# Weight tiles of a decoder block are loaded at most 15 places ahead of their use

## The chip, the cores and the metric

The kernel runs on all 8 cores of one Trainium2 chip. Each core computes 128 of the 1024 output rows and loads every weight for itself; nothing is exchanged between cores. The time of a run is the device time of the slowest core in microseconds (us).

## What is computed

One layer of a hybrid decoder trunk on x (1 x 1024 x 1024, float32), then a last RMSNorm:

```python
h = _rmsnorm(x, attn_norm_w[l])
(hq, hf, hi, hg, sq, sk, sv, dq, dk, dv, gate_logits) = _split_cols(h @ w_in[l])
y_a = hgrn2_mixer(...) @ w_hgrn_out[l]          # gated linear recurrence
y_b = stick_breaking_mixer(...) @ w_sb_out[l]   # stick-breaking attention
y_c = diff_attention_mixer(...) @ w_diff_out[l] # differential attention with a bias by distance
x = x + ((g_a * y_a + g_b * y_b + g_c * y_c) @ w_out[l])
x = x + conv_glu_ffn(_rmsnorm(x, ffn_norm_w[l]), w_up, conv_w, conv_b, w_down)
```

## The kernel before

**Weights and units.** All weights are cut into 150 units of 512 KB (128 x 1024 float32), numbered in the order of their use (list UNITS). Units 0 to 63 belong to the input projection, of which 40 to 63 are the gate columns. Units 64 to 75 are the three branch projections (groups named "y" in the code, two groups of four products to a unit), 76 to 83 the output projection ("out"), 84 to 149 the MLP: 44 "up" units and 22 "down" units, mostly up, up, down. Units 92, 95 and 98 are the first three downs.

**One order for all engines.** A Python list, ORDER, holds every step of the program; each engine walks the same list and issues its own part of each step, in order. TensorE's part of ("mm", g, part) is one product of group g. A unit counts as used when its last product is done; TensorE then raises the signal done (or down_ps), which used_wait(engine, n) waits for.

**Loads.** SyncE issues every load from one in-order queue (load_unit, L735 to L759). There are 31 places of 512 KB for raw units in SBUF: raw (9), raw_w (8), raw_k (8), raw_v (2) and raw_a (4); the last four sets come free as earlier stages end. make_places plans which place a unit gets (PLACES) and the step of ORDER at which it may be issued (ISSUED_AT). load_unit waits until the earlier holder of the place is used, and until the unit 12 before it has landed. By that plan units 64 to 77 are issued when the unit 17 before them is used, and from unit 78 on the distance grows, to 27 for units 93 to 102 and 33 or 34 for units 109 to 149. Between the units the same queue carries other loads: the bias of each differential-attention head (load_bias, L767; heads 2 and 3 at the steps ("da_turn", 0) and ("da_turn", 1)) and final_w (L819, behind unit 98).

**Split units.** A down unit is not used raw: ScalarE copies it into W_late as the high part ("hi" step, L915), GpSimd subtracts it from the raw tile for the low part ("lo" step, L844), and TensorE multiplies with both (L473 to L475). The "hi" of a down waits for its load. W_late has three slots, so the "hi" steps of units 92, 95 and 98 stand early in ORDER:

```python
# places in ORDER, with the steps that matter here
1260 ("hi", unit 92)   1265 ("hi", unit 95)   1269 ("hi", unit 98)
1262 to 1337           the 64 products of the eight out groups
1282 to 1338           ("evac", out group 0 to 7)
1339 ("norm2",)        1340 on: the products of up
```

At ("evac", out d) VectorE adds the residual (x2, L1236), which frees the PSUM bank, and ScalarE squares the result (sq2, L980). At norm2 TensorE sums the eight squares over partitions (L1854, the d-th product waits for the d-th square), then adds x2 into the PSUM tile of the later result (L1858); ScalarE makes the root (L1169, L1171) and VectorE h2 (L1546), which up needs. All later downs have their "hi" right after the down nine units before is used.

**Differential attention.** For head u SyncE loads a bias tile, GpSimd adds a mask to it (L850, in da_logits of the head before), VectorE adds it to the logits (L1532), takes the maximum (L1405) and, after ScalarE's exponentials, makes the weights (L1413 to L1418), which TensorE transposes (L1836).

Of the kernel before, what the change touches and what calls it, by code (L numbers as in the profile page):

```python
# [75 lines left out]
HG, SB, DA = range(3)  # L76
# [65 lines left out]
def make_groups():  # L142

    groups = []
    add = lambda kind, args, unit, parts=KT: groups.append((kind, args, AT[unit], parts))
    values = lambda b, w: [add("V", (b, half, i), ("in", W_IN[w] + 2 * (half == RIGHT))) for half, i in value_order(b)]
    col = lambda w, u: ("in", W_IN[w] + u)
    for q in range(CHUNKS):
        for half in [half for half, i in value_order(HG) if i == q]:
            add("V", (HG, half, q), ("in", W_IN["hv"] + 2 * (half == RIGHT)), KT if q >= RAW_CHUNKS else 2 * KT)  # L150
        for kind, u in own_after(q):
            add(kind, (HG, u), col("hq" if kind == "Q" else "hg", u))
    for u in range(4):
        for h in range(2):
            add("F", (u, h), col("hf", u))
    values(SB, "sv")
    for u in range(4):
        if u == 0:
            add("Q", (SB, u), col("sq", u))
        add("K", (SB, u, 0), col("sk", u))  # L160
        if u:
            add("Q", (SB, u), col("sq", u))
        add("K", (SB, u, 1), col("sk", u))
    values(DA, "dv")
    for u in range(4):
        for h in range(2):
            add("K", (DA, u, h), col("dk", u))
    for u in range(4):
        add("Q", (DA, u), col("dq", u))
    for n in range(3 * KT):  # L170
        add("gate", (n,), col("gate", n))
    for b in range(3):
        for d in range(KT):
            add("y", (b, d), ("branch", b, d // 2), BT)
    for d in range(KT):
        add("out", (d,), ("out", d))
    for f in range(FT):
        for i in range(2):
            add("up", (f, i), ("up", f + FT * i))
    return groups  # L180


GROUPS = make_groups()
GROUP_AT = {(kind, args): g for g, (kind, args, _, _) in enumerate(GROUPS)}


def last_unit(g, part):

    kind, args, unit, parts = GROUPS[g]
    if kind == "V":  # L190
        b, half, i = args
        ends = {(HG, BOTH, NT - 1): 4, (SB, BOTH, NT - 1): 2, (SB, RIGHT, 1): 2, (DA, LEFT, NT - 1): 2,
                (DA, RIGHT, NT - 1): 2}
        return ends.get(args, 0) if part == parts - 1 else 0
    if kind in ("F", "K"):
        return 1 if args[-1] == 1 and part == parts - 1 else 0
    if kind == "y":
        return 1 if args[1] % 2 == 1 and part == parts - 1 else 0
    return 1 if part == parts - 1 else 0
# [16 lines left out]
def is_split(n):  # L216
    kind, *args = UNITS[n]
    parts = ("hv", "hf", "sv", "sk", "dv", "dk")
    return kind == "down" or (kind == "in" and any(W_IN[w] <= args[0] < W_IN[w] + 4 for w in parts))
# [212 lines left out]
def make_places():  # L432

    step_at = {}
    for at, step in enumerate(ORDER):
        step_at[step] = at
    group_end = {}
    for g, (_, _, unit, parts) in enumerate(GROUPS):
        for i in range(last_unit(g, parts - 1)):
            group_end[unit + i] = step_at["mm", g, parts - 1]  # L440

    def released(n):
        if n < SLOTS:
            return max(step_at["lo", n], step_at["mm", GROUP_AT["V", (HG, n // 2, RAW_CHUNKS - 1)], 2 * KT - 1])
        return step_at["lo", SPLIT_OF[n]] if is_split(n) else group_end[n]

    slot = 0
    free = []
    for count, at in ((RAW_SLOTS, lambda i: 0),
                      (W_RAW, lambda i: group_end[SPLITS[LATE - SLOTS + i // 2]]),  # L450
                      (K_RAW, lambda i: step_at["da_logits", HEADS - 1, 1]),
                      (V_RAW, lambda i: step_at["da_pv", HEADS - 1]),
                      (A_RAW, lambda i: step_at["evac", GROUP_AT["y", (DA, KT - 1)]])):
        for i in range(count):
            free.append((at(i), slot))
            slot += 1
    places, issue, last = [], [], 0
    for n in range(len(UNITS)):
        at, slot = min(free)
        free.remove((at, slot))  # L460
        last = max(last, at, step_at["norm", 2] if n == SLOTS else step_at["norm", 0] if n == SLOTS + OWN_BETWEEN else 0)
        places.append(slot)
        issue.append(last)
        free.append((max(released(n), last), slot))
    return places, issue


PLACES, ISSUED_AT = make_places()


def product(eng, out, a_hi, a_lo, b_hi, b_lo, start, stop):
# [38 lines left out]
def program(nc, dram, out):  # L510
    with ExitStack() as outer:
# [167 lines left out]
        def raw_of(n):  # L679
            slot = PLACES[n]  # L680
            for tiles, count in ((raw, RAW_SLOTS), (raw_w, W_RAW), (raw_k, K_RAW), (raw_v, V_RAW), (raw_a, A_RAW)):
                if slot < count:
                    return tiles[:, slot]
                slot -= count
# [7 lines left out]
        def raw_loaded(eng, n):  # L692
            eng.wait_ge(raw_in[n % IN_FLIGHT], 16 * (n // IN_FLIGHT + 1))

        def split_wait(eng, i):

            engine = lo_by(i)
            eng.wait_ge(s[f"lo_{engine}"], count_to(lo_by, engine, i))
# [6 lines left out]
        def used_wait(eng, n):  # L705
            signal, count = USED[n]
            eng.wait_ge(s[signal], count)
# [19 lines left out]
        def _(sp):  # L727
# [7 lines left out]
            def load_unit(n):  # L735
                slot = PLACES[n]
                earlier = [m for m in range(n) if PLACES[m] == slot]
                if earlier:
                    if is_split(earlier[-1]):
                        split_wait(sp, SPLIT_OF[earlier[-1]])  # L740
                        if earlier[-1] < SLOTS:
                            sp.wait_ge(s["done"], g_of("V", HG, earlier[-1] // 2, RAW_CHUNKS - 1) + 1)
                    else:
                        used_wait(sp, earlier[-1])
                elif RAW_SLOTS <= slot < RAW_SLOTS + W_RAW:

                    used_wait(sp, SPLITS[LATE - SLOTS + (slot - RAW_SLOTS) // 2])
                elif slot >= RAW_SLOTS + W_RAW + K_RAW + V_RAW:

                    sp.wait_ge(s["m_sum"], 2 * KT)  # L750
                elif slot >= RAW_SLOTS + W_RAW + K_RAW:

                    sp.wait_ge(s["da_pv"], HEADS)
                elif slot >= RAW_SLOTS:

                    sp.wait_ge(s["lg_ps"], 1 + 2 * HEADS)
                if n >= IN_FLIGHT:
                    raw_loaded(sp, n - IN_FLIGHT)
                sp.dma_start(raw_of(n), dram["weights"][n]).then_inc(raw_in[n % IN_FLIGHT], 16)  # L759
# [9 lines left out]
            load_x(0)  # L769
            sp.dma_start(small[:, 0:2 * KT + 14], dram["small"]).then_inc(s["const_in"], 16)  # L770
            load_unit(0)
            load_unit(1)
            load_unit(2)
            load_x(1)
            load_unit(3)
# [1173 lines left out]
```

## Time and profile before

| | |
|---|---|
| runs shown | 610.03 and 625.95 us, median 617.99 |
| the profiled execution | 609.51 us |
| its span, slowest core (core 6) | 607.5 us |
| spans of the eight cores | 605.8 to 607.5 us |
| granted TensorE clock of the cores | 0.997 to 1.000 |
| TensorE busy | 587.1 us (97%) |
| VectorE, ScalarE, GpSimd busy | 271.5, 226.3, 170.9 us |
| read from HBM | 88.18 MB |

The span runs from the first to the last instruction of a core; the execution's time is 2.0 us longer. All readings are of core 6. A busy share is the share of the span in which the engine had an instruction in work. Times of the trace count from the start of the span.

### The profile page before, as it was taken

Reading aid. Unit: us, or ns where it says so; the run is one execution under the profiler, and the core shown is the slowest. Engines: PE = TensorE matmul, PEld = TensorE weight load, DVE = VectorE, ACT = ScalarE, POOL = GpSimd, SP = SyncE. Lnnn points to the kernel's source line nnn. Section 1 sums busy time; section 2 is a strip of 40 time slices with the busy share of each in tenths; the row PEclk is TensorE's granted clock in tenths of the full one; section 3 lists DMA queues with packets and bytes.
Section 4 is the critical chain, followed back from the end, with each engine's and each line's share of the span. In section 5 each row is a group of like instructions: output and inputs, shape, how many; then the busy total and the mean of one; then the engine's idle time right before and its main releaser. Section 6 shows DMA issues by size and latency. Waiting matters only on the chain.

```text
span 607.5 us, 10093 instructions; the slowest of 8 cores (605.8 to 607.5 us)
## 1 busy us (share of the span) xinstructions
PE 587.1 (97%) x4008; PEld 522.2 (86%) x4008; DVE 271.5 (45%) x525; ACT 226.3 (37%) x454; POOL 170.9 (28%) x141
## 2 busy tenths in 40 slices
PE   4999999999999999999999999998999999999996
PEld 4977987888889778889998889798889999999995
DVE  3987215444543377775300111345443235444443
ACT  4763044443222165555411102123341334444445
POOL 0000463220007565553234000402100403444443
PEclk9999999999999999999999999999999999999999
DMA  8493273010002412110021343998599999999000
GB/s 251 163 300 109 71 245 101 36 40 30 1 1 70 146 64 70 36 42 29 2 70 36 105 138 101 300 300 250 175 268 332 343 312 334 341 320 313 1 2 35
DMA packets 25933, 89.37 MB, mean 147 GB/s; under 512 B 2984, under 2 KB 4232, under 8 KB 25888
## 3 DMA queue, kind: packets, MB, share of 16 engines
q1 hardware_dynamic: 25888, 88.73, 45.4%
q8 instruction: 32, 0.52, 0.4%
q14 instruction: 13, 0.11, 0.1%
HBM read 88.18 MB, written 0.54 MB: 146 GB/s over the span
## 4 chain that ended last, share of the span: by engine, by line
PE 87%; DVE 5%; ACT 3%; issue 2%; DMA 1%; SPq 0%; ACTq 0%
PE ps L1562 29%; PE ps L473 15%; PE ps L475 15%; PE ps L474 15%; PE ps L1571 3%; PE ps L1660 2%; PE ps L1826 1%; DMA raw<-in_weights 1%; PE ps L1668 1%; PE ps L1770 1%; PE ps L1847 1%; PE ps L1680 1%; PE ps L1836 1%; DVE da_lg L1418 1%; DVE hg_e L1275 1%
## 5 line engine op out<-in xcount | busy, mean ns | idle before, releaser
L473 PE MATMUL ps<-W,hT 128*128 128x256 f32 (+1 forms) x256 | 85.7, 335 | 0.3 <-DVE hT L1479 0.3
L474 PE MATMUL ps<-W,hT 128*128 128x256 f32 (+1 forms) x256 | 83.1, 325 | 0.0
L475 PE MATMUL ps<-W,hT 128*128 128x256 f32 (+1 forms) x256 | 83.0, 324 | 0.0
L473 PE MATMUL ps<-hT,W 128*128 128x512 f32 x192 | 77.3, 403 | 0.0
L475 PE MATMUL ps<-hT,W 128*128 128x512 f32 x192 | 76.1, 396 | 0.0
L474 PE MATMUL ps<-hT,W 128*128 128x512 f32 x192 | 76.1, 396 | 0.0
L834 POOL TENSOR_SCALAR W<-raw 128x1024 fp32r<-128x1024 f32 x20 | 21.5, 1073 | 178.4 <-PE ps L475 178.4
L1562 PEld LDWEIGHTS ps<-h_own,raw 128*128 128x128 f32 x480 | 56.2, 190 | 3.8 <-issue 3.1
L1562 PE MATMUL ps<-h_own,raw 128*128 128x130 f32 x480 | 58.1, 276 | 0.0
L473 PEld LDWEIGHTS ps<-W,hT 128*128 128x128 f32 x256 | 48.7, 190 | 4.9 <-issue 1.7
L475 PEld LDWEIGHTS ps<-W,hT 128*128 128x128 f32 x256 | 48.8, 190 | 4.1
L474 PEld LDWEIGHTS ps<-W,hT 128*128 128x128 f32 x256 | 48.6, 190 | 3.4 <-issue 0.2
L844 POOL TENSOR_TENSOR W<-raw,W 128x1024 fp32r<-128x1024 f32 x20 | 48.0, 2401 | 1.7
L475 PEld LDWEIGHTS ps<-hT,W 128*128 128x128 f32 x192 | 36.2, 188 | 8.7
L473 PEld LDWEIGHTS ps<-hT,W 128*128 128x128 f32 x192 | 36.2, 188 | 7.9
L474 PEld LDWEIGHTS ps<-hT,W 128*128 128x128 f32 x192 | 36.2, 189 | 7.7
L1309 DVE SCALAR_TENSOR_TENSOR c<-ps,conv,c 128x128 f32<-128x128 f32 x44 | 15.4, 350 | 51.4 <-ACT c L992 51.4
L992 ACT ACTIVATE c<-ps,conv 128x128 f32<-128x128 f32 x44 | 20.0, 457 | 41.4 <-PE ps L1562 41.4
L1216 DVE TENSOR_TENSOR k<-ps,k 128x512 fp32r<-128x512 f32 x8 | 5.5, 691 | 66.9 <-ACT k L948 66.9
L1562 PE MATMUL ps<-h,raw_w 128*128 128x130 f32 x224 | 27.7, 275 | 0.0
L1562 PEld LDWEIGHTS ps<-h,raw_w 128*128 128x128 f32 x224 | 26.8, 190 | 0.6
L844 POOL TENSOR_TENSOR W_late<-raw,W_late 128x1024 fp32r<-128x1024 f32 x7 | 16.5, 2360 | 38.4 <-ACT W_late L915 38.4
(262 smaller groups left out, 1121.0 us busy)
## 6 DMA issues: line engine op xcount, KB each, us to landing
raw<-in_weights SPq DMA_DIRECT2D x81, 512.0 KB, 7.0
raw_w<-in_weights SPq DMA_DIRECT2D x34, 512.0 KB, 13.1
raw_k<-in_weights SPq DMA_DIRECT2D x22, 512.0 KB, 15.5
xr<-in_x SPq DMA_DIRECT2D x8, 512.0 KB, 8.3
raw_a<-in_weights SPq DMA_DIRECT2D x8, 512.0 KB, 15.6
raw_v<-in_weights SPq DMA_DIRECT2D x5, 512.0 KB, 15.6
da_bias<-bias_rows SPq DMA_DIRECT2D x4, 448.0 KB, 10.4
x_own<-in_x_own SPq DMA_DIRECT2D x1, 520.0 KB, 10.1
```

The lines of the kernel that those rows point to most:

```text
L473: eng.matmul(out, a_hi, b_hi, start=start, stop=False, skip_group_check=True)
L474: eng.matmul(out, a_hi, b_lo, start=False, stop=False, skip_group_check=True)
L475: return eng.matmul(out, a_lo, b_hi, start=False, stop=stop, skip_group_check=True)
L834: return pool.tensor_scalar(out_ap, in_ap, 1.0, 0.0, ALU.mult, ALU.add)
L844: pool.tensor_tensor(ring(n, 1), raw_of(SPLITS[n]), f32(ring(n, 0)), ALU.subtract).then_inc(s["lo_pool"], 1)
L992: act.activation(c[:, f % C_SLOTS, i], bank(g % BANKS)[:, OWN], ACT.Identity, bias=taps[:, 3:4], scale=taps[:, 2:3]).then_inc(s["c0_ok"], 1)
L1275: dve.tensor_tensor(hge[:], suffix[:], hge[:], ALU.subtract).then_inc(s["arg_ok"], 1)
L1309: dve.scalar_tensor_tensor(out=ci, in0=ps_g[:, 1:1 + P], scalar=taps[:, 1:2], in1=ci, op0=ALU.mult, op1=ALU.add).then_inc(s["c1_ok"], 1)
L1418: dve.scalar_tensor_tensor(out=lg[:, 0], in0=lg[:, 1], scalar=rl, in1=lg[:, 0], op0=ALU.mult, op1=ALU.add).then_inc(s["w_ready"], 1)
L1562: return pe.matmul(bank(g % BANKS)[:, 0:NQ], raw_of(n)[:, kt], moving, start=first, stop=last, skip_group_check=True)
L1571: return pe.matmul(bank(g % BANKS)[:, cols], x_of(q)[:, k], raw_of(unit)[:, k], start=k == 0, stop=k == KT - 1, skip_group_check=True)
L1660: mm = pe.matmul(bank(4 + h)[:, NQ * n:NQ * (n + 1)], k_sb[rows, u % 2, key_rows(j)], q_sb[rows, u % 2], start=True, stop=True, skip_group ...
```

## The change

From the first branch unit on (PACED, which is 64), load_unit waits in addition until the unit 15 places before is used. Nothing else is changed; places and issue steps are planned as before.

```diff
 PLACES, ISSUED_AT = make_places()
+PACED, AHEAD = GROUPS[GROUP_AT["y", (HG, 0)]][2], 15
...
                     sp.wait_ge(s["lg_ps"], 1 + 2 * HEADS)
+                if n >= PACED:
+                    used_wait(sp, n - AHEAD)
                 if n >= IN_FLIGHT:
                     raw_loaded(sp, n - IN_FLIGHT)
                 sp.dma_start(raw_of(n), dram["weights"][n]).then_inc(raw_in[n % IN_FLIGHT], 16)
```

## Rows read from the trace of the kernel before

**Rows 1.** Page, parts 1 and 2: busy time, then 40 slices of the span.
```profile
PE 587.1 (97%) x4008; PEld 522.2 (86%) x4008; DVE 271.5 (45%) x525; ACT 226.3 (37%) x454; POOL 170.9 (28%) x141
...
PE   4999999999999999999999999998999999999996
...
GB/s 251 163 300 109 71 245 101 36 40 30 1 1 70 146 64 70 36 42 29 2 70 36 105 138 101 300 300 250 175 268 332 343 312 334 341 320 313 1 2 35
```

**Rows 2.** Waits of TensorE, core 6: us in total, times, longest.
```profile
PE ps L1571 <- DMA raw<-in_weights: 8.6, 1, 8.6
PE ps L1836 <- DVE da_lg L1418: 3.5, 3, 1.8
```

**Rows 3.** Windows of the MLP: length, busy (count) by engine, PEclk, DMA, GB/s.
```profile
520.00:540.00 20.00, 20.00 (x155) 18.94 (x155) 9.53 (x24) 9.58 (x22) 9.56 (x5) 1.00 1.01 337
...
560.00:580.00 20.00, 20.00 (x155) 18.95 (x155) 9.61 (x25) 9.59 (x21) 9.54 (x5) 1.00 0.05 19
```

**Rows 4.** Timeline of ScalarE from 474: start, length, operation, [idle before <-releaser].
```profile
475.72 1.06 ACT L915 ACTIVATE W_late<-raw_v 128x1024 fp32r<-128x1024 f32 x1 [15.29 <-DVE m L1300]
476.68 1.04 ACT L915 ACTIVATE W_late<-raw_w 128x1024 fp32r<-128x1024 f32 x1
480.03 1.06 ACT L915 ACTIVATE W_late<-raw 128x1024 fp32r<-128x1024 f32 x1 [2.31 <-DMA raw<-in_weights]
480.99 1.15 ACT L980 ACTIVATE sq<-x 128x130 f32<-128x130 f32 x4
...
489.00 0.31 ACT L980 ACTIVATE sq<-x 128x130 f32<-128x130 f32 x1 [1.48 <-DVE x L1236]
490.46 0.37 ACT L1169 ACTIVATE r<-ps,small 128x130 f32<-128x130 f32 x1 [1.15 <-PE ps L1854]
```

**Rows 5.** The chain that ended last, from 470 to 500.
```profile
469.95 18.69 PE ps L1562 x167
488.64 1.79 PE ps L1854 x16
490.43 1.79 PE ps L1858 x16
492.21 7.83 PE ps L1562 x70
```

**Rows 6.** SyncE's queue near 467: unit 98, then final_w.
```profile
467.18 0.33 SPq L759 DMA_DIRECT2D raw<-in_weights  x1
467.56 0.43 SPq L819 DMA_DIRECT2D final_w<-in_final_w  x1
```

**Rows 7.** Time from issue to landing of unit loads issued between 421 and 440.
```profile
L759 SPq DMA_DIRECT2D raw<-in_weights x7: 327/328/328, 421.7 to 438.7; - x7
...
DMA to landing us min/median/max: 3.8/4.4/4.8
```

**Rows 8.** The same for the 19 loads issued between 475 and 500.
```profile
DMA to landing us min/median/max: 13.2/17.6/20.0
```

**Rows 9.** Timeline of TensorE at the start of the kernel.
```profile
8.56 3.50 PE L1571 MATMUL ps<-raw,xr 128*128 128x128 f32 x16 [8.56 <-DMA raw<-in_weights]
...
12.79 3.74 PE L1571 MATMUL ps<-raw,xr 128*128 128x128 f32 x32
```

**Rows 10.** SyncE's queue, 400 to 424: bias loads (L767), units 66 and 72 alone.
```profile
401.43 0.42 SPq L767 DMA_DIRECT2D da_bias<-bias_rows  x1
...
405.51 0.33 SPq L759 DMA_DIRECT2D raw_w<-in_weights  x1
...
417.40 0.42 SPq L767 DMA_DIRECT2D da_bias<-bias_rows  x1
...
423.52 0.33 SPq L759 DMA_DIRECT2D raw<-in_weights  x1
```

**Rows 11.** GpSimd adding the mask to the bias of heads 2 and 3.
```profile
411.61 2.08 POOL L850 TENSOR_TENSOR da_bias<-da_bias,da_pad 128x896 f32<-128x896 f32 x1 [12.04 <-DMA da_bias<-bias_rows]
...
424.33 2.09 POOL L850 TENSOR_TENSOR da_bias<-da_bias,da_pad 128x896 f32<-128x896 f32 x1 [9.72 <-DMA da_bias<-bias_rows]
```

**Rows 12.** VectorE, heads 1 and 2 of the differential attention.
```profile
411.92 1.79 DVE L1405 TENSOR_TENSOR small<-small 128x2 f32<-128x2 f32 x1
...
424.41 0.69 DVE L1532 CUSTOM_DVE_ANT_0 da_lg<-ps,da_bias 128x512 f32<-128x512 f32 x1 [0.59 <-PE ps L1826]
...
428.12 0.16 DVE L1405 TENSOR_TENSOR small<-small 128x2 f32<-128x2 f32 x1
...
431.84 0.16 DVE L1415 TENSOR_TENSOR small<-small 128x1 f32<-128x1 f32 x1
```

**Rows 13.** ScalarE in the MLP: the splits of units 104 and 107.
```profile
512.98 1.06 ACT L915 ACTIVATE W_late<-raw_a 128x1024 fp32r<-128x1024 f32 x1 [0.79 <-PE ps L475]
...
517.96 1.06 ACT L915 ACTIVATE W_late<-raw_v 128x1024 fp32r<-128x1024 f32 x1 [0.80 <-PE ps L475]
```

## The prediction

> **What bounds the kernel now.** The spans and clocks of the cores come first: eight cores within 1.7 us and all at the full granted clock, so one core speaks for all. Then the page: TensorE is busy for 97% of the span, and from slice 25 on, where the change acts, it is at nine tenths in every slice [rows 1]. TensorE's waits add up to little. The longest, 8.6 us, is for the first weights at the start; the only one in the region of the change is in the differential attention, 3.5 us over three heads, for VectorE's last step L1418 [rows 2]. The stages behind are bound by TensorE alone, so the question is which wait the new pace can put in front of it.
>
> **What less traffic can give: nothing.** The loads run at 300 to 340 GB/s from slice 29 to 36 and then stop, because they are up to 34 units ahead [rows 1]. That makes a test in the trace itself: in the MLP TensorE does 155 matmuls in 20 us beside 337 GB/s, and 155 beside 19 GB/s; VectorE, ScalarE and GpSimd are within 0.1 us of each other too [rows 3]. Spreading the traffic is costed at 0, and no gain from it stands in the sum.
>
> **What the added wait holds back, part by part.** The wait is SyncE's, in order; behind a waiting unit stand all later units and the bias loads and final_w. It concerns 86 loads. For 83 of them the question is whether they still come in time.
>
> *Raw units (up, out, branch).* In the MLP three units are used in 517.96 - 512.98 = 4.98 us [rows 13], so 15 places are 24.9 us; in the branch and output stages a unit takes 1.79 us or slightly less, 15 are some 26 us. A load takes 3.8 to 4.8 us from issue to landing where its queue is short [rows 7] and 13.2 to 20.0 us where it is long [rows 8]. Both fit. The queue will be short: use asks for 1.57 MB per 4.98 us, 316 GB/s, in the MLP and 0.524 MB per 1.79 us, 293 GB/s, before it, against the 337 GB/s that was moved [rows 3]. Cost 0; if that cover goes, see the rivals.
>
> *Downs from unit 101 on.* Their "hi" on ScalarE comes right behind the use of the unit nine before, so six places, 9.95 us, after the new release. A load of 4.4 us is there. Cost 0; up to 10 us it stays 0.
>
> *Units 92, 95 and 98.* Here the cover is gone. Their "hi" steps stand in ScalarE's order at 1260 to 1269, ahead of all eight squares of the output groups; in the trace ScalarE does three L915 and then L980 [rows 4]. Unit 98 was issued at 467.18, far ahead [rows 6]. Now it may be issued only when unit 83 is used, and unit 83 is the last output group: its last product ends at 488.64 [rows 5]. ScalarE stands before the "hi" of 98 until then and cannot square anything, though all x2 but the last are long there. VectorE does not wait for ScalarE here, so TensorE itself reaches 488.64 on time (no deadlock), and then has only the sums of squares to do, which it cannot. The chain from there:
> - issue and load of unit 98: 4.4 us, the median of the short queue [rows 7], to 493.04. Its bounds are 3.8 and 4.8 from the same row; 292 GB/s of demand leaves no backlog.
> - its "hi", L915: 1.06 us, to 494.10 [rows 4]
> - eight squares back to back: 1.15 us for four, so 2.30, to 496.40 [rows 4]
> - the last of the sums, about 0.25 us (an eighth of 1.79), to 496.65
> - L1858, 1.79 us, to 498.44 [rows 5]; the root and h2 run beside it, as now (L1169 starts at 490.46, 1.15 us behind the last square [rows 4], and up starts at 492.21 without a wait).
>
> Up starts at 498.44 in place of 492.21: **+6.2 us** (5.6 to 6.6). Everything behind is bound by TensorE, so it reaches the end whole. The waits for 92 and 95 are inside this: each holds only ScalarE, which has nothing else to do.
>
> **TensorE's clock.** TensorE would stand from 488.64 to about 494.4, 5.8 us. The trace has one longer idle stretch, 8.6 us at the start, and behind it 16 matmuls of 128x128 took 3.50 us where 32 took 3.74 a little later [rows 9]: the lower of the two levels, 1.2 in place of 2.4 GHz, although the granted clock reads 1.00. Behind the longest wait inside the kernel, 1.8 us [rows 2], nothing is slow. 5.8 us lies between; it is nearer to 8.6, and I take the slow case. Cost: the 16 matmuls of the sums take 3.5 us from 494.4, to 497.9, in place of 496.65, **+1.3**. Bounds: 0, if the clock stays, and 1.3 + 1.7 = 3.0 if L1858 runs slowly too.
> The Trainium skill ("TensorE: Matmul & The Clock Gate", section "Why this matters for your kernels") warns of idle gaps between bursts of matmuls as the cause of a return to the lower clock; by it the drop comes and the sum below is 617.6; without it the sum would be 616.3. No row shows a gap of this length.
>
> **The bias loads.** load_bias of head 2 (401.43) stands behind unit 64, whose release moves from the use of unit 47 to that of unit 49; unit 66 takes unit 49's place and marks that moment, 405.51. So +4.5 us to about 405.9. Head 3 (417.40) stands behind unit 70, which now waits for unit 55: 423.52, marked by unit 72, so about 423.9 [rows 10]. From issue to GpSimd's L850 it took 10.2 and 6.9 us [rows 10, 11]. Head 2's bias is then masked by 416.1 + 2.4 = 418.5 at the latest and needed at 424.41; head 3's by 433.3 and needed at about 439.7, one head (15.3 us) later [rows 12]. Both hidden. But L850 meets other VectorE work. In the trace a 2-element L1405 took 1.79 us, ending at 413.71 where L850 ended at 413.69, and 0.16 us for head 2 [rows 11, 12]: VectorE was held by GpSimd. Moved to 412.8 or later, L850 frees that L1405, worth up to 1.0 us: the longest of the three waits, 1.8, becomes what the other two are, (3.5 - 1.8) / 2 = 0.85 [rows 2]. Moved to 430.8 to 432.9, L850 of head 3 lies over L1415 (431.84) on the chain to TensorE's wait, up to +1.1. Bounds -1.0 and +2.2 (both heads held); I take **+0.6**, since the loss is on every core whose bias lands so, and the gain only where there was a hold.
>
> **Sum.** 609.5 (the profiled execution: span 607.5 and 2.0 around it) + 6.2 + 1.3 + 0.6 = **617.6 us**, a ratio of 1.013. The median of the two runs shown, 617.99, is half-way between 610.03, which the profiled execution matches, and 625.95; the sum is made against the former.
>
> **The rivals.**
> - *The clock holds.* 5.8 us of idle may be too short to lower it. Then 609.5 + 6.2 + 0.6 = 616.3. For: the only drop is behind 8.6 us. Chance 0.20.
> - *Unit 98 waits in a full queue (slower by over 2%).* If the 16 DMA engines still have a backlog at 488.7, the load takes 13.2 us or more [rows 8] in place of 4.4: +8.8 on the stall, 626.4. It decides from the 2% on, that is from a load of 4.4 + (621.7 - 617.6) = 8.5 us. For: eight cores stream at once at 87% of what was moved at best. Against: with issues 1.8 to 4 us apart the loads landed in 3.8 to 4.8 us on all the same eight cores [rows 7]. Chance 0.08. In the MLP the same would cost less: a down is hidden up to 24.9 - 1.06 - 2.4 - 1.4 = 20.0 us, the longest time in rows 8.
> - *Not slower (609 us).* The added wait would never be the last one for units 92 to 98, so that the change does nothing it says. Unit 98 would then have to be released by 467; the order says 488.6. Only the freed L1405 would be left, -0.5. Chance 0.04.
> - *A bias comes too late.* From 10 us more than its 6.9 or 10.2 the logits wait, one us for each: some 620. Chance 0.04.
>
> **How the numbers follow.** My forecast, stall with clock drop, has 0.60; the clock that holds 0.20; the rest as above, with 0.04 left for what I have not named. Low end: 609.5 + 5.6 + 0 - 1.0 = 614.1, less the 0.3% by which runs differ, 612.3. High end: 609.5 + 6.6 + 3.0 + 2.2 = 621.3, with the same 622.5. Change and no change can be told apart here at about 2%, 12.2 us: slower by that needs 621.7, which the full queue gives and the far end of the rest, 0.12 together. Faster by it has no mechanism, 0.01.
>
> **What will show it.** In the profile after, L915 of unit 98 starts near 493 with an idle time that a DMA ended, the eight L980 follow it, TensorE's longest wait in the kernel's body is at L1854, about 5.5 us, for ScalarE or the load, and its 16 matmuls span about 3.5 us. Loads land 4 to 8 us from issue from 440 on, and the GB/s of slices 36 to 39 are no longer near zero. If TensorE has no wait at L1854, or several in the MLP behind L915, I am wrong about where the cover ends. If the load of unit 98 took more than 8 us, I am wrong about the queue.

## The result

| | before | after |
|---|---|---|
| median, first comparison | 617.76 us (10 runs) | 639.32 us (11 runs) |
| lowest | 609.43 | 637.1 |
| ratio after / before | | 1.052 [1.044, 1.061] |
| the profiled execution | 609.51 | 636.76 |
| its spans by core | 605.8 to 607.5 | 616.1 to 634.7 |

The change makes the kernel slower by over 2%; the forecast was 617.6 us with a range up to 622.5, and the result lies above it. The ratio leaves out the executions that ran long by their own kernel's measure, such as those of 650 us and more, so it is not the quotient of the two medians, which is 1.035.

In the code of after every line behind the new wait has moved by 3: L915, L980, L1854, L1858 and L759 of the prediction are L918, L983, L1857, L1861 and L762 here, L850 is L853, L1415 is L1418, L1418 is L1421, L1836 is L1839.

**The cores first.** Before, one core spoke for all. Now two stand apart, with a lower mean clock:

```profile
core 1: 620.3 us, clock 0.989
core 2: 634.7 us, clock 0.957
core 3: 634.6 us, clock 0.957
core 4: 618.3 us, clock 0.991
```

So there are two costs: 9 to 13 us, which the six other cores show alone (616.1 to 620.3 us, against 605.8 to 607.5 before), and 14 to 18 more on the pair of cores 2 and 3.

**The page** is of core 2, the slowest. The row of the clock and the row of GB/s, against [rows 1] (slices are counted from 0):

```profile
PEclk9999999999999999999999999999999788888887
...
GB/s 252 137 307 93 98 247 87 34 34 1 0 1 134 134 35 65 34 35 2 67 31 103 124 103 316 237 218 177 173 265 272 104 282 269 278 257 279 272 39 33
```

The change does what it says: the loads no longer pile up and then stop; slices 32 to 37 move 257 to 282 GB/s, the last two 39 and 33. In slice 31 the clock dips, and from slice 32 on it stays near eight tenths.

**The cost on every core** is in the chain of core 2, against [rows 5] (start, length, what):

```profile
479.90 9.30 PE ps L1565 x83
...
489.25 6.36 DMA raw<-in_weights
...
495.63 1.06 ACT W_late L918
496.69 0.21 ACT sq L983
...
497.03 3.54 PE ps L1857 x16
500.58 1.78 PE ps L1861 x16
502.36 9.65 PE ps L1565 x84
```

The last output product ends at 489.20; then nothing of TensorE's stands in the chain until 497.03. Its waits say who ended it, against [rows 2]:

```profile
PE ps L1857 <- ACT sq L983: 7.8, 1, 7.8
PE ps L1839 <- DVE da_lg L1421: 3.5, 3, 1.7
```

ScalarE's timeline shows why the squares were late, against [rows 4]: the three splits of units 92, 95 and 98 each wait for a load, and the eight squares follow behind the third, back to back.

```profile
484.47 1.06 ACT L918 ACTIVATE W_late<-raw_v 128x1024 fp32r<-128x1024 f32 x1 [23.49 <-DMA raw_v<-in_weights]
490.67 1.06 ACT L918 ACTIVATE W_late<-raw_w 128x1024 fp32r<-128x1024 f32 x1 [5.14 <-DMA raw_w<-in_weights]
495.63 1.06 ACT L918 ACTIVATE W_late<-raw 128x1024 fp32r<-128x1024 f32 x1 [3.90 <-DMA raw<-in_weights]
496.60 1.70 ACT L983 ACTIVATE sq<-x 128x130 f32<-128x130 f32 x8
500.62 0.37 ACT L1172 ACTIVATE r<-ps,small 128x130 f32<-128x130 f32 x1 [2.32 <-PE ps L1857]
```

**The cost on the pair** is in the windows of core 2, against [rows 3] (length, busy and count of PE, PEld, DVE, ACT, POOL, then granted clock, DMA share, GB/s):

```profile
490.00:500.00 10.00, 2.97 (x14) 3.00 (x15) 0.00 (x0) 3.72 (x10) 4.69 (x2) 0.67 0.56 200
500.00:510.00 10.00, 10.00 (x90) 10.00 (x90) 3.99 (x14) 3.75 (x9) 0.00 (x0) 0.99 0.29 98
510.00:520.00 10.00, 10.00 (x72) 9.74 (x71) 5.41 (x18) 3.71 (x11) 0.00 (x0) 0.82 0.97 272
...
560.00:580.00 20.00, 20.00 (x133) 19.16 (x132) 6.45 (x20) 8.16 (x16) 7.92 (x4) 0.81 0.85 269
```

Around the idle stretch the mean is 0.67: here the clock is at its lower level, 0.50, for part of the time. From 500 to 510 it is back at 0.99. From 510 to the end it is at 0.81, and TensorE does 133 matmuls in 20 us where it did 155. It is busy all the time and waits for nothing: no list of waits shows this cost, only the clock and the count of a window do. TensorE's work in this stage is the same as before.

### The profile page after: what moved, and what is told of

The parts are those of the page before. It is cut to its first block, busy times and chain, and to the rows that moved or that the text cites. A ratio compares the mean times of both kernels' runs of the same rounds, so it can differ in the third digit from the quotient of the medians.

```text
span 634.7 us, 10093 instructions; the slowest of 8 cores (616.1 to 634.7 us)
## 1 busy us (share of the span) xinstructions
PE 606.4 (96%) x4008; PEld 541.7 (85%) x4008; DVE 263.9 (42%) x525; ACT 225.7 (36%) x454; POOL 171.6 (27%) x141
## 4 chain that ended last, share of the span: by engine, by line
PE 88%; DVE 5%; ACT 3%; DMA 2%; issue 2%; SPq 0%; ACTq 0%
PE ps L1565 30%; PE ps L474 15%; PE ps L476 14%; PE ps L475 14%; PE ps L1574 3%; DMA raw<-in_weights 2%; PE ps L1663 2%; PE ps L1829 1%; PE ps L1850 1%; PE ps L1671 1%; PE ps L1773 1%; PE ps L1683 1%; PE ps L1839 1%; DVE da_lg L1421 1%; DVE hg_e L1278 1%
## 5 line engine op out<-in xcount | busy, mean ns | idle before, releaser
L1565 PE MATMUL ps<-h,raw_w 128*128 128x130 f32 x224 | 32.0, 303 | 0.0
L1565 PEld LDWEIGHTS ps<-h,raw_w 128*128 128x128 f32 x224 | 31.3, 217 | 0.6
L1565 PE MATMUL ps<-h,raw 128*128 128x130 f32 x192 | 28.1, 304 | 0.0
## 6 DMA issues: line engine op xcount, KB each, us to landing
x_own<-in_x_own SPq DMA_DIRECT2D x1, 520.0 KB, 10.2
```

The lines of the kernel that those rows point to most:

```text
L1565: return pe.matmul(bank(g % BANKS)[:, 0:NQ], raw_of(n)[:, kt], moving, start=first, stop=last, skip_group_check=True)
```

## The experiments

Theories at the start: the stall at norm2 (units 92 to 98) is the cost on every core; the limited clock is either a consequence of the stall, or of the even traffic in the MLP, or of neither. A "pair" below is cores 0/1, 2/3, 4/5 or 6/7; it counts as limited where its two cores have a mean granted clock under 0.98. Each batch ran on a chip of its own, beside runs of the kernel before on the same chip.

### First batch (chip 14): which units are paced

Pace only from unit 99 on (no stall, bias loads as before, nearly all of the MLP's even traffic), and only up to unit 98 (stall and late bias loads, hardly any even traffic):

```diff
-                if n >= PACED:
+                if n >= 99:                 # from99
+                if PACED <= n <= 98:        # to98
```

> The pace starts at unit 99 instead of 64: tile 98 is loaded as early as before, the MLP's loads are paced at 15 as in the changed kernel. Theory A (the idle stretch at norm2 and the restart behind it lower the clock): no wait at the norm2 sums, no clock below 1.00 that the kernel before doesn't have, 609 to 610 us, ratio 1.00. Theory B (loads that run beside the whole MLP lower the clock, whatever happens at norm2): a pair of cores at a granted clock of 0.81 in the MLP in nearly every execution, 625 us or more, ratio 1.025 or more.

> Only units 64 to 98 are paced: the stall at norm2 stays as in the changed kernel, and from unit 99 on loads run ahead as before. Theory A: wait of 8 us at the norm2 sums, TensorE at half clock for some 7 to 10 us, then 0.81 on a pair of cores: 637 to 639 us, ratio 1.05. Theory B: 617 to 620 us (stall alone), mean clocks 0.99 on all cores, ratio 1.015.

The whole change, but ScalarE does the three early splits behind the root of norm2, where nothing waits for them yet:

```diff
-                if kind == "hi":
+                if kind == "hi" and LATE <= args[0] < LATE + LATE_SLOTS:
+                    pass
+                elif kind == "hi":
...
                     act.preload_act_table_set(SILU_SET)
+                    for i in range(LATE, LATE + LATE_SLOTS):
+                        split_hi(i)
```

> The changed kernel, all pacing kept, but ScalarE makes the high parts of units 92, 95 and 98 behind the root of norm2 instead of ahead of the squares. Both theories: no wait at the norm2 sums. Theory A: the whole loss goes, 609 to 610 us, ratio 1.00. Theory B: 0.81 stays in the MLP, 625 us or more.

On this chip no execution of any kernel had a core at its full clock: in those of before two pairs were at 0.948 to 0.958 and the other two at about 0.98 or lower, and its median was 632.12 us. So it can't tell what limits the clock, but it tells the rest with every kernel limited. Medians: from99 633.23 (1.002), to98 644.01 (1.019), late_split 636.52 (1.007). The even traffic costs 1 us at most; what costs is in the units up to 98, and of its 11.9 us the moved splits take back 7.5. The other 4.4 are what the whole change costs here without the stall. On the other chips the same kernel costs 1 to 2 us. Late bias loads are in it, but how much of the 4.4 is theirs and how much is a longer time at the limited clock was not shown.

### Second batch (chip 2): the limited clock, and the stall without pacing

Before and after unchanged, and a kernel in which nothing is paced, but ScalarE is kept from the squares by six extra copies of unit 98 behind the last output product:

```diff
-                if kind == "hi":
+                if kind == "hi" and args[0] == LATE + 2:
+                    act.wait_ge(s["done"], g_of("out", KT - 1) + 1)
+                    raw_loaded(act, SPLITS[args[0]])
+                    for i in range(6):      # stall6; 2 in stall2
+                        act.activation(ring(args[0], 0), raw_of(SPLITS[args[0]]), ACT.Copy).then_inc(s["hold"], 1)
+                        act.wait_ge(s["hold"], i + 1)
+                    split_hi(args[0])
+                elif kind == "hi":
```

> The kernel before, unchanged, profiled on this chip beside the others. Theory A: where this chip runs it at full clock it takes 609 to 610 us; in executions at 625 or more the granted clock falls to 0.81 somewhere behind 460 us. Theory B: the same. It is the base that the others are read against: on another chip the kernel before took 632 us, with the clock at 0.81 from 463 us on in several cores.

> The changed kernel, unchanged. Theory A: the stall of 8 us and the half clock cost 9 to 11 us on every core, whatever the chip; on a chip where the kernel before keeps its full clock the ratio is 1.05, on one where it is limited in the MLP anyway 1.02. Theory B: the ratio is the same 1.05 everywhere.

> The kernel before with no pace; ScalarE waits for the last output group and copies the high part of unit 98 six extra times, one after the other, before the squares: TensorE stands for about 8 us at norm2 with every weight in place. Theory A: the same time as the changed kernel, within 3 us, the granted clock at 0.50 for 7 to 10 us and then as in the changed kernel. Theory B: some 10 us above the kernel before and no more.

> The changed kernel with the high parts of units 92, 95 and 98 made behind the root of norm2, on this chip. Theory A: no wait at the norm2 sums and the time of the kernel before, within 4 us (on the first chip 636.5 against 632.1). Theory B: as slow as the changed kernel less the 10 us of the stall.

The lines of this kernel, and of stall2 in the third batch, are numbered otherwise: the sums of squares are L1861 and the extra copies L1064.

Here most executions had at least two pairs free. Against before where no pair was limited (610.1 to 613.1 us): after 1.019 [1.015, 1.024] (622.5 to 623.3), stall6 1.017 [1.012, 1.022] (620.7 to 621.9), late_split 1.002 [0.998, 1.005]. The stall alone, with all loads as before, is nearly the whole of it. The expectation that after would be at 1.05 wherever before keeps its clock missed: it is 1.02. TensorE in stall6, on a core at full clock, and ScalarE ahead of it:

```profile
497.89 3.80 PE L1861 MATMUL ps<-sq,ones 128*128 128x130 f32 x16 [7.96 <-ACT sq L980]
```
```profile
489.96 6.49 ACT L1064 ACTIVATE W_late<-raw 128x1024 fp32r<-128x1024 f32 x6 [10.95 <-PE ps L1569]
```

An idle time of 7.96 us made by copies does the same as one made by a load: the 16 sums take 3.80 us, against 3.54 behind 7.8 us on core 2 of after.

The limited clock turned out not to be the change's own. In the profile of before_again cores 4 and 5 were limited, and in the windows of core 4 it is over long before the changed region (the expectation had it behind 460 us):

```profile
20.00:170.00 150.00, 150.00 (x744) 130.09 (x743) 70.10 (x101) 55.13 (x102) 28.54 (x21) 0.81 0.34 102
180.00:600.00 420.00, 414.80 (x3004) 374.66 (x3003) 175.16 (x377) 145.75 (x304) 132.95 (x111) 1.00 0.52 163
```

Limited pairs: before 20 of 76, after 4 of 20, stall6 6 of 24, late_split 8 of 40. No difference on this chip.

### Third batch (chip 8): the length of the idle time

AHEAD = 18 in place of 15, so that unit 98 is released three output units earlier; stall2, the kernel above with two copies; and the two from before:

> The changed kernel once more, for the count of executions. So far it kept its full clock in the MLP in 3 of 5 executions on one chip and in none of 14 on another; the kernel before in 4 of 13 and 5 of 10. Theory A1 (the restart behind the stall makes a fall to 0.81 more likely): on any chip fewer executions at full clock than the kernel before. Theory A2 (the fall to 0.81 is the chip's and falls on both kernels alike): equal shares within chance. Both: 9 to 13 us more than the kernel before where both keep their clock, ratio 1.02.

> The changed kernel with the three high parts behind norm2. Both theories: ratio 1.00, since the stall is gone (1.0016 so far). A1: as many executions at full clock as the kernel before; A2: the same.

> The changed kernel with 18 places ahead instead of 15: unit 98 is released with unit 80 used, 5.4 us earlier, lands near 489, and ScalarE's squares end some 2 us late. Theory A (the load of unit 98 ends the wait): the wait at the norm2 sums is 0.5 to 2 us, TensorE stays at full clock, ratio 1.003 to 1.006. Rival (anything else in the pacing costs): ratio over 1.01.

> The kernel before, no pace, two extra copies on ScalarE behind the last output group: TensorE stands 3 to 4 us at norm2. Theory A: half of the stall of the changed kernel; if the granted clock stays at 1.00 the ratio is 1.006 to 1.008, if it falls to 0.50 for some us, as behind the 8 us, 1.009 to 1.013. It tells how much of the loss is idle time and how much is the clock.

Medians: before 625.85, after 639.05 (1.021), late_split 627.58 (1.003), ahead18 631.88 (1.010), stall2 649.82. The median of stall2 compares unlike clocks and is no price of its stall: all of its pairs were limited, 28 of 28, against 12 of 44 of before.

What the idle time does to the clock is in TensorE's own rows. The sums in ahead18, core 0 and then core 3, and in stall2, core 0, with a window over both groups of 16:

```profile
489.74 2.03 PE L1857 MATMUL ps<-sq,ones 128*128 128x130 f32 x16 [1.98 <-ACT sq L983]
```
```profile
489.57 3.68 PE L1857 MATMUL ps<-sq,ones 128*128 128x130 f32 x16 [2.18 <-ACT sq L983]
```
```profile
492.61 3.81 PE L1861 MATMUL ps<-sq,ones 128*128 128x130 f32 x16 [3.61 <-ACT sq L980]
...
492.60:499.00 6.40, 6.39 (x32) 6.40 (x33) 1.80 (x7) 3.24 (x10) 2.09 (x1) 0.55 0.76 267
```

Behind 1.98 us the 16 sums take 2.03, behind 2.18 they take 3.68, at a granted clock of 0.50; all seven cores of ahead18 that waited 2.18 to 3.33 us took 3.25 to 3.68. 3.6 us of idle time give the same slow sums as 8.0. From the start of the sums to the start of up it is 3.6 us at full clock, 5.0 to 5.3 on those seven cores and 5.2 to 6.6 behind waits of 3.6 us and more in stall2, stall6 and after. So waits of 2.2 to 3.3 us already pay 1.4 to 1.7 us for the clock, and those of 3.6 to 9.3 us 1.6 to 3.0. That is why ahead18 missed its expectation (full clock, 1.003 to 1.006) and came out at 1.010: the slow matmuls add to a wait of 2 to 3.3 us.

On this chip the share of limited pairs was higher in the kernels with an idle time: before 12 of 44, late_split 13 of 32, after 24 of 32, ahead18 21 of 32, stall2 28 of 28. It set in between 500 and 510 us and held to the end, also in late_split, which has no idle time there; its core 4:

```profile
480.00:495.00 15.00, 15.00 (x136) 15.00 (x136) 3.90 (x14) 5.75 (x11) 1.18 (x1) 1.00 0.95 290
495.00:510.00 15.00, 15.00 (x117) 14.73 (x117) 8.96 (x23) 6.53 (x17) 5.82 (x3) 0.88 0.79 263
510.00:600.00 90.00, 90.00 (x590) 86.06 (x589) 30.54 (x91) 36.82 (x78) 36.93 (x16) 0.81 0.81 259
```

### Fourth batch (chip 11): stall and bias loads apart

Pace from unit 78 on (stall, bias loads as before); the same with the late splits (neither); pace only units 64 to 77 (bias loads delayed, no stall); and the whole change.

```diff
-                if n >= PACED:
+                if n >= 78:                 # from78, late78
+                if PACED <= n < 78:         # only77
```

> The pace starts at unit 78: units 64 to 77 and with them the two bias loads go out as before, unit 98 is still held until unit 83 is used. Theory A (two costs: the stall at norm2, some 10 us, and the later bias loads, some 3 us on the core they hit): the wait of 8 us stays, the fall to 0.50 near 420 to 440 us on some core goes; 1 to 3 us less than the changed kernel, ratio 1.015 where both run at the same clock. Rival (the bias loads cost nothing): the same time as the changed kernel, ratio 1.02.

> Pace from unit 78 on and the three high parts behind norm2: neither stall nor later bias loads, while the MLP's loads are paced as in the changed kernel. Theory A: ratio 1.000, within 0.3%, so that the paced MLP costs and gives nothing. Rival (paced traffic beside the MLP costs something of its own): ratio 1.004 or more.

> Only units 64 to 77 are paced: the bias loads go out 4.5 and 6 us later, everything from unit 78 on as before, no stall. Theory A: 1 to 4 us more than the kernel before, ratio 1.002 to 1.006, with a wait of 2 us or more at the transposes of the differential attention on the slowest core and a stretch of 0.50 near 420 to 440 us. Rival: ratio 1.000.

> The changed kernel beside the three others on this chip, and for the count of pairs of cores at 0.81. Theory A: 12 us over the kernel before at the same clock, ratio 1.02, and more pairs at 0.81 than in the kernel before and in the two kernels without the stall. Rival: as many pairs at 0.81 in all five.

| | bias loads as before | bias loads delayed |
|---|---|---|
| no stall | late78: 609.76 lowest, before 609.32 | only77: 1.001 [0.999, 1.003] |
| stall | from78: 1.017 [1.015, 1.019] | after: 1.020 [1.017, 1.022] |

The stall is 1.017, 10 us; the bias loads add 0.001 to 0.003, 1 to 2 us of the slowest core. For only77 1.002 to 1.006 was expected; it came out a little lower, 1.001. Limited pairs: before 14 of 68, after 3 of 24, from78 6 of 32, late78 6 of 28, only77 10 of 56: again no difference, where more were expected in after.

late78 was profiled with all cores free, spans 606.1 to 607.8 us. That is the price of the pace alone. Windows of core 1 in the MLP, and the landing times of the units issued between 500 and 545, against [rows 3] and [rows 8]:

```profile
520.00:540.00 20.00, 20.00 (x155) 18.93 (x155) 9.52 (x24) 9.49 (x20) 9.55 (x5) 1.00 1.00 324
560.00:580.00 20.00, 20.00 (x155) 18.95 (x155) 9.50 (x24) 9.58 (x21) 9.54 (x5) 1.00 1.01 319
...
DMA to landing us min/median/max: 4.4/6.3/7.2
```

155 matmuls beside 319 to 324 GB/s, as many as beside 337 and 19 before. Nothing gained, nothing lost; only this one execution of late78 had every pair at full clock.

The profile of after on this chip had all cores free too, 615.9 to 620.8 us, and so gives the clean terms. Core 6, the slowest, from the last output product on:

```profile
479.97 11.88 PE ps L1565 x106
...
491.90 6.17 DMA raw<-in_weights
...
498.09 1.06 ACT W_late L918
499.15 0.21 ACT sq L983
...
499.49 3.81 PE ps L1857 x16
503.30 2.37 PE ps L1861 x16
505.67 6.37 PE ps L1565 x57
```

Up starts at 505.67, before at 492.21 [rows 5]: +13.5, and the span is 13.3 longer than that of [rows 1]. 3.2 of it are there already at the end of the last output product, 491.85 against 488.64. Most of that comes from the bias loads. While GpSimd masks the late bias of head 3, VectorE is at the weights of head 2 (heads count from 0), against [rows 11] and [rows 12]:

```profile
431.31 2.08 POOL L853 TENSOR_TENSOR da_bias<-da_bias,da_pad 128x896 f32<-128x896 f32 x1 [14.67 <-DMA da_bias<-bias_rows]
```
```profile
431.61 1.80 DVE L1418 TENSOR_TENSOR small<-small 128x1 f32<-128x1 f32 x1
```

The transposes of heads 1 and 2 on TensorE, before and then after:

```profile
418.81 1.09 PE L1836 MATMUL ps<-ident,da_lg 128*128 128x128 f32 x8 [1.83 <-DVE da_lg L1418]
434.04 1.09 PE L1836 MATMUL ps<-ident,da_lg 128*128 128x128 f32 x8 [0.84 <-DVE da_lg L1418]
```
```profile
418.56 1.09 PE L1839 MATMUL ps<-ident,da_lg 128*128 128x128 f32 x8 [0.90 <-DVE da_lg L1421]
435.58 1.49 PE L1839 MATMUL ps<-ident,da_lg 128*128 128x128 f32 x8 [2.61 <-DVE da_lg L1421]
```
```profile
436.00:440.00 4.00, 4.00 (x24) 4.00 (x22) 0.69 (x1) 0.60 (x1) 0.00 (x0) 0.57 0.18 73
```

L1418, one element in each partition, begins inside L853 and ends when it ends, at 433.4. Head 2's wait grew by 1.8 us, from 0.84 to 2.61, while head 1's fell by 0.9, since L853 of head 2 no longer meets its L1408 (the waits for L1421 grew from 3.5 to 4.4 in all). Behind the 2.61 us the clock is at a mean of 0.57 for 4 us, which loses 1.7. Waits and clock are 2.6 of the 3.2 us; what the rest is was not traced.

The Trainium skill ("SBUF — State Buffer", section "Who interferes with whom") says that a VectorE instruction with two SBUF inputs contends with a GpSimd instruction that reads SBUF, and that the order of issue decides which of the two is held. L1418, with 1.80 us in place of 0.16, begun 0.3 us behind L853 and ending with it, agrees.

## Why the prediction was wrong, step by step

- **What bounds the kernel, and what the traffic gives.** Right: late78 and from99 are the even traffic without the stall, 609.76 and 1.002, with the cost put at 0.
- **Units 64 to 91, and from 101 on, come in time.** Right: TensorE has no wait in the MLP behind L918 in any profile of after.
- **Units 92, 95, 98.** Right in every link and its order; the size that counted was that of the load. The load of 98 was taken at 4.4 us from seven loads issued at 421 to 439 [rows 7]. Issued at 491.9, it took 6.17, on core 2 of the first profile 6.36. The loads issued on that core at 485 to 489 took 6.4 to 6.6. The two stretches, before around [rows 7] and after ahead of unit 98:

```profile
420.00:440.00 20.00, 18.84 (x158) 17.01 (x157) 8.66 (x24) 8.18 (x10) 2.57 (x3) 1.00 0.61 177
```
```profile
480.00:490.00 10.00, 9.19 (x83) 8.99 (x81) 1.69 (x6) 1.06 (x1) 2.35 (x1) 1.00 0.92 269
```

A DMA share of 0.61 with 177 GB/s stands against 0.92 with 269. A median of a quiet stretch was used for a busy one, and the bound of 4.8 was from the same quiet row. +1.8. The eight squares, put at 2.30 us, took 1.70; that changed nothing, as the slow sums ran beside them and took longer.
- **The clock.** The drop came, as in the likeliest case. The sums took 3.81 us where 3.5 was taken (+0.3), and L1861 2.37 where 1.79 was (+0.6); the upper bound of 3.0 covered it. "Behind 1.8 us nothing is slow" was true of before and no safe distance: 1.90 (core 1 of only77), 2.18 and 2.61 us were enough.
- So the stall with its clock: 7.5 predicted, 7.5 + 1.8 + 0.3 + 0.6 = **10.2 measured** (505.67 - 491.85 = 13.82, less 1.79 + 1.79 that were there).
- **The bias loads.** The predicted collision took place within 0.5 us of the predicted time (L853 of head 3 at 431.31; 430.8 was predicted), and the predicted gain at head 1 came too (0.9 us). 0.6 was taken for both: measured 2.6 on the slowest core of one profile, with 3.2 in all ahead of the stall, and 1 to 2 us in the times. What the bound of 2.2 lacked was the clock behind the longer wait.
- **The sum.** With these sizes it is 609.5 + 10.2 + 3.2 = 622.9 at full clock; after measured 622.5 to 623.3 on chip 2 and 621.1 to 622.9 on chip 11. At full clock the forecast of 617.6 was 5 us too low, at the edge of its range. That edge was itself added up wrong: 0.3% of 621.3 is 1.9, which gives 623.2 and not 622.5.
- **The steps that failed.** The larger one is the sentence under the sum that chose the base. The two runs shown were 610.03 and 625.95. I made the sum against the first since the profile matched it, and let the second count for nothing: a pair of cores at a clock of 0.81, worth some 16 us, stands nowhere in the sum, the range or the rivals. 625.95 is the time that the kernel before has with such a pair (chip 8: 625.2 to 626.7), and with the measured 12 to 13.4 us on top it gives 638 to 639.3, where the median was 639.32. In the first comparison each of the 14 executions of after had at least one pair limited (35 of 56 pairs), while five of ten of before took 609.4 to 610.2 us, its time at full clock. So the 1.052 is two things: 1.02 for the stall and the bias loads, and some 16 us because limited executions of after stand against free ones of before. The former was shown at equal clock: after 1.019, 1.020 and 1.021 on chips 2, 11 and 8 (about 2%, and on chips 2 and 11 not told from it), and to98 1.019 on chip 14. The smaller failure is in the terms: the load of unit 98 at 4.4 us where 6.2 was measured, and the bias loads at 0.6 where it was 1 to 3. The other base alone would not have saved the forecast: 625.95 + 8.1 = 634.1.
- **Rivals and signs.** The full queue (load of 13.2 us or more, 626.4 us) did not happen: 6.2 us. The clock that holds did not. A bias too late did not: VectorE was held by GpSimd's work on it, not by its absence. Of the signs, the wait at L1854 came with 7.8 us where 5.5 was expected. The GB/s of the last slices came only in part: slice 37 moved 272, but 38 and 39 moved 39 and 33. And slice 29 of [rows 1] moved 268 GB/s; the 300 to 340 begin at slice 30.

**What stays open** is what sets the limited clock off. Ruled out as the sole cause are the even traffic (late78 has it, at 6 of 28 pairs against 14 of 68) and the idle time (before and late_split are limited without it). A higher share behind an idle time was counted on chip 8, is in line with the first comparison, and is absent on chips 2 and 11, so whether the change itself makes the limited clock more frequent is not shown; on chip 14 nothing is free of it. Traffic, idle time and pair were varied; the chip was not in my hand, and it made the largest difference.

None of the versions beats the kernel before; late78 (one execution at full clock) and from99 equal it.

## What to carry to other kernels

Before a load is delayed, list every engine that stands in order behind its first reader: here the cover of the load was some 25 us (15 places) by the order of TensorE and nothing by the order of ScalarE, which had three splits ahead of eight squares. Price a moved load by the busiest stretch it can land in, and an idle time of TensorE by its length plus the slow matmuls behind it. Where the times of the kernel before fall into two groups, make the sum against each, and look at the clock of every core before a ratio is explained.

## What the runs showed of the hardware

- **A third granted clock.** Beside 1.00 and 0.50 TensorE is granted 0.81, in pairs of neighbouring cores, with 130 to 134 matmuls of the MLP in 20 us in place of 155. Dense matmuls alone don't bring it: the kernel before runs 600 us at 1.00 on all eight cores in many executions. The Trainium skill ("TensorE: Matmul & The Clock Gate", Part 1, "Seeing it yourself") describes a peak-current limiter that takes a whole die to 13/16 of the clock once three of its cores run dense matmuls. The value agrees, 0.81. The rest differs here, and the measurement decides: all four cores of a die stay at 1.00 in many executions, and in others the limit takes two of them and leaves the other two at 1.00.
- **Short waits lower the clock too.** Idle times of TensorE of 1.90, 2.18, 2.61, 3.61 and 7.96 us each brought a stretch at 0.50, of 3.4 us with the 2.18 and of 10 us with the 7.96, 5 of them still in the idle time; one of 1.98 us did not, and neither did the 1.8 us of [rows 2]. The Trainium skill ("TensorE: Matmul & The Clock Gate", section "Why this matters for your kernels") names idle gaps between bursts as what sends the clock back; the rows agree on that.
- **A tiny instruction can take 1.8 us.** L1418 on 128x1 (0.16 us by itself) started inside GpSimd's L853 on core 6 of the profile of after on chip 11, and ended with it. It was held where the bias landed late: 1.80, 1.42 and 1.31 us on cores 6, 7 and 0, where L853 began at 431.31, 430.67 and 430.29, and 0.53 us or less on the other five, where it began by 429.43. Those three cores took 620.1 to 620.8 us, the others 615.9 to 618.0, in one execution of one program. Not every VectorE operation is held: L1532 at 424.41, with one input in PSUM, took its 0.69 us beside L850 [rows 11, 12].
